# Seven block products per weight block, all by digits, in an fp32 three-block transformer kernel

### What is the reference?

```python
D_MODEL, SEQ, DEPTH, D_FF = 1024, 256, 2, 4096
...
        h = rmsnorm(x, norm_mlp[i])
        x = x + jnp.square(jax.nn.relu(h @ w_ff1[i])) @ w_ff2[i]
...
```

### What does the change do?

The seventh block product is taken by digits too: `DIGIT_SUMS` goes from 2 to 3, so that ScalarE copies and VectorE lowers `t_sums[2]` as well, VectorE makes the low part of the hidden block that this product reads (`last_low`), and TensorE does six fp32r matmuls in place of two fp32 ones per tile. ScalarE rectifies the next ff1 unit ahead of the copies of `t_sums[1]` and `t_sums[2]`. VectorE's operations stand in another order: between two sums of which one needs the other stand operations that need neither (the low part of the hidden sums, the low part of the second column half of the next ff1 tile, low parts of forms). The low parts of the column half and of the right half of a `w_ff2` tile come after the four sums and one more low part, and TensorE waits for three forms where it waited for one. In the first tile of an MLP two hidden units are rectified ahead of the copy of the hidden sums. GpSimd's second clearing waits for a later event.

```diff
-DIGIT_SUMS = 2
+DIGIT_SUMS = 3
 DIGIT_FORMS = 2 + DIGIT_SUMS
...
-    S_WIDTH = 256 * DIGIT_FORMS
+    S_WIDTH = 4 * 256
...
+    last_low = sig("last_low", LAST)
...
-                pe.wait_ge(form_lo.sem, st.at(form_lo, DIGIT_FORMS * m + 1))
+                pe.wait_ge(form_lo.sem, st.at(form_lo, DIGIT_FORMS * m + 2))
...
                 if not first:
-                    pe.wait_ge(form_lo.sem, st.at(form_lo, DIGIT_FORMS * m + 1))
+                    pe.wait_ge(form_lo.sem, st.at(form_lo, DIGIT_FORMS * m + 3))
                     for o, v in ((bank[4], 1), (bank[1], 0)):
                         for u in range(2):
                             mm(o, hid_hi[:, s + 2 * u + v, 0:P], w[:, u, v, 0:BANK], False, final and u == 1 and v == 0)
-                sh, sl, sums_ = s_hi[n % 2], s_lo[n % 2], s_sum[n % 2]
+                sh, sl = s_hi[n % 2], s_lo[n % 2]
 
                 def by_digits(o, form, hi, low, stop, signal):
                     for u in range(2):
@@ -793,22 +794,18 @@
                                  stop and u == 1, signal if u == 1 else None)
 
                 pe.wait_ge(s_low.sem, st.at(s_low, m + 1))
-                pe.wait_ge(form_lo.sem, st.at(form_lo, DIGIT_FORMS * m + 2))
+                pe.wait_ge(form_lo.sem, st.at(form_lo, DIGIT_FORMS * m + 3))
                 by_digits(bank[5], 2, right_hi[:, :, 1, :], w[:, :, 1, BANK:D], False, None)
                 by_digits(bank[7], 0, right_hi[:, :, 0, :], w[:, :, 0, BANK:D], final, form_used)
-                pe.wait_ge(form_lo.sem, st.at(form_lo, DIGIT_FORMS * m + 3))
                 by_digits(bank[3], 1, t_hi[0], t_lows[pre][0], final, form_used)
-                if DIGIT_SUMS > 1:
-                    pe.wait_ge(form_lo.sem, st.at(form_lo, DIGIT_FORMS * m + 4))
-                    by_digits(bank[2], 3, t_hi[1], t_lows[pre][1], final, form_used)
-                else:
-                    pe.wait_ge(t_summed.sem, st.at(t_summed, 4 * m + 3))
-                    for u in range(2):
-                        mm(bank[2], s_form(sums_, 3, u), t_sums[pre][1][:, u, :], first and u == 0, final and u == 1,
-                           form_used if u == 1 else None)
-                pe.wait_ge(t_summed.sem, st.at(t_summed, 4 * m + 4))
+                pe.wait_ge(form_lo.sem, st.at(form_lo, DIGIT_FORMS * m + 4))
+                by_digits(bank[2], 3, t_hi[1], t_lows[pre][1], final, form_used)
+                pe.wait_ge(last_low.sem, st.at(last_low, m + 1))
+                pe.wait_ge(form_lo.sem, st.at(form_lo, DIGIT_FORMS * m + 5))
                 for u in range(2):
-                    mm(bank[6], hid_f[:, s + 2 * u + 1, P:S], t_sums[pre][2][:, u, :], first and u == 0, False)
+                    f = s + 2 * u + 1
+                    products(bank[6], hid_hi[:, f, P:S], hid_lo[:, f, P:S], t_hi[2][:, u, :], t_lows[pre][2][:, u, :],
+                             first and u == 0, False, None)
...
-    def act_right_forms(st, act, tiles, pre, n):
+    def act_right_forms(st, act, tiles, pre, n, between):
 
         at, m = tiles.index(f"{pre}ff2.{n}"), seventh(pre, n)
         act.wait_ge(t_summed.sem, st.at(t_summed, 4 * m + 1))
@@ -1317,9 +1314,10 @@
         form_free(st, act, tiles, pre, n, 2)
         act.wait_ge(t_summed.sem, st.at(t_summed, 4 * m + 2))
         act.activation(right_hi, blocks(ring[at % RING][:, :])[:, :, :, BANK:D], ACT.Copy).then_inc(st.up(form_hi), 1)
-        if DIGIT_SUMS > 1:
-            act.wait_ge(t_summed.sem, st.at(t_summed, 4 * m + 3))
-            act.activation(t_hi[1], t_sums[pre][1], ACT.Copy).then_inc(st.up(form_hi), 1)
+        between()
+        for i in range(1, DIGIT_SUMS):
+            act.wait_ge(t_summed.sem, st.at(t_summed, 4 * m + 2 + i))
+            act.activation(t_hi[i], t_sums[pre][i], ACT.Copy).then_inc(st.up(form_hi), 1)
...
-            act_right_forms(st, act, tiles, pre, 0)
-            hidden(1)
+            act_right_forms(st, act, tiles, pre, 0, lambda: hidden(1))
         hidden(2)
+        hidden(3)
         act_hidden_forms(st, act, pre, 0)
-        hidden(3)
         act_split(st, act, tiles, splits, f"{pre}ff1.2")
         act_hidden_forms(st, act, pre, 1)
         act_column_forms(st, act, tiles, pre, 1)
-        act_right_forms(st, act, tiles, pre, 1)
+        act_right_forms(st, act, tiles, pre, 1, lambda: hidden(4))
         for n in range(2, LAST):
-            hidden(2 * n)
             act_split(st, act, tiles, splits, f"{pre}ff1.{n + 1}", (0,))
             hidden(2 * n + 1)
             act_split(st, act, tiles, splits, f"{pre}ff1.{n + 1}", (1,))
             act_hidden_forms(st, act, pre, n)
             act_column_forms(st, act, tiles, pre, n)
-            act_right_forms(st, act, tiles, pre, n)
-        hidden(2 * LAST)
+            act_right_forms(st, act, tiles, pre, n, lambda: hidden(2 * n + 2))
...
-    def dve_form_sums(st, dve, tiles, pre, n):
-
-        at = tiles.index(f"{pre}ff2.{n}")
-        w = blocks(ring[at % RING][:, :])
-        b11, b12, b21, b22 = (w[:, :, v, c * BANK:(c + 1) * BANK] for v in range(2) for c in range(2))
-        sums_ = ((t_sums[pre][0], b22, b12), (b12, b12, b11), (t_sums[pre][1], b22, b12), (t_sums[pre][2], b21, t_sums[pre][1]))
-        dve.wait_ge(tile_in[at % RING].sem, st.at(tile_in[at % RING], 16 * (at // RING + 1)))
-        for (o, a, b), nth in zip(sums_, (3, None, 4, 5)):
-            if nth:
-                form_free(st, dve, tiles, pre, n, nth)
-            dve.tensor_tensor(o, a, b, ALU.subtract).then_inc(st.up(t_summed), 1)
-            dve.wait_ge(st.last.sem, st.reached())
-
-    def dve_form_lows(st, dve, tiles, pre, n, which):
-
-        at, m = tiles.index(f"{pre}ff2.{n}"), seventh(pre, n)
-        w, lo = blocks(ring[at % RING][:, :]), blocks(w_lo[at % RING][:, :])
-        forms = [(1, lo[:, :, :, 0:BANK], w[:, :, :, 0:BANK], col_hi), (3, lo[:, :, :, BANK:D], w[:, :, :, BANK:D], right_hi)]
-        forms += [(2 * i + 2, t_lows[pre][i], t_sums[pre][i], t_hi[i]) for i in range(DIGIT_SUMS)]
-        for i in which:
-            nth, low, v, hi = forms[i]
-            dve.wait_ge(form_hi.sem, st.at(form_hi, DIGIT_FORMS * m + nth))
-            dve.tensor_tensor(low, v, hi.bitcast(F32), ALU.subtract).then_inc(st.up(form_lo), 1)
-
-    def dve_hidden_sums(st, dve, pre, n):
-
-        h = hid_f[:, 4 * (n % 2):4 * (n % 2) + 4, :].rearrange("p (u v) t -> p u v t", v=2)
+    def dve_hidden_parts(st, dve, pre, n):
+
+        s = 4 * (n % 2)
+        h = hid_f[:, s:s + 4, :].rearrange("p (u v) t -> p u v t", v=2)
         a11, a12, a21, a22 = (h[:, :, v, t * P:(t + 1) * P] for t in range(TT) for v in range(2))
         s1, s3, s4, s2 = (s_form(s_sum[n % 2], i) for i in range(4))
         dve.wait_ge(hid_hi_ready.sem, st.at(hid_hi_ready, FB // 2 * mlp_nth(pre) + 2 * n + 2))
         dve.tensor_tensor(s1, a21, a22, ALU.add).then_inc(st.up(dve_step), 1)
+        first_sum = st.reached()
         dve.tensor_tensor(s3, a11, a21, ALU.subtract).then_inc(st.up(dve_step), 1)
-        dve.wait_ge(st.last.sem, st.reached())
+        dve.wait_ge(dve_step.sem, first_sum)
         dve.tensor_tensor(s2, s1, a11, ALU.subtract).then_inc(st.up(dve_step), 1)
-        dve.wait_ge(st.last.sem, st.reached())
+        second_sum = st.reached()
+        hi, lo, h = (v[:, s:s + 4, :].rearrange("p (u v) t -> p u v t", v=2)[:, :, 1, P:S] for v in (hid_hi, hid_lo, hid_f))
+        dve.tensor_tensor(lo, h, hi.bitcast(F32), ALU.subtract).then_inc(st.up(last_low), 1)
+        dve.wait_ge(dve_step.sem, second_sum)
         dve.tensor_tensor(s4, a12, s2, ALU.subtract).then_inc(st.up(s_summed), 1)
-        dve.wait_ge(st.last.sem, st.reached())
-
-    def dve_hidden_first(st, dve, pre, n):
-
-        s = 4 * (n % 2)
+        dve.wait_ge(s_summed.sem, st.at(s_summed, seventh(pre, n) + 1))
         hi, lo, h = (v[:, s:s + 4, 0:P] for v in (hid_hi, hid_lo, hid_f))
-        dve.wait_ge(hid_hi_ready.sem, st.at(hid_hi_ready, FB // 2 * mlp_nth(pre) + 2 * n + 2))
         dve.tensor_tensor(lo, h, hi.bitcast(F32), ALU.subtract).then_inc(st.up(hid_lo_ready, 2), 2)
+
+    def dve_forms(st, dve, tiles, pre, n, after_first, after_second, after_columns):
+
+        at, m = tiles.index(f"{pre}ff2.{n}"), seventh(pre, n)
+        w, low = blocks(ring[at % RING][:, :]), blocks(w_lo[at % RING][:, :])
+        b11, b12, b21, b22 = (w[:, :, v, c * BANK:(c + 1) * BANK] for v in range(2) for c in range(2))
+        t1, t2, t4 = t_sums[pre]
+
+        def lower(nth, o, v, hi):
+            dve.wait_ge(form_hi.sem, st.at(form_hi, DIGIT_FORMS * m + nth))
+            dve.tensor_tensor(o, v, hi.bitcast(F32), ALU.subtract).then_inc(st.up(form_lo), 1)
+
+        dve.wait_ge(tile_in[at % RING].sem, st.at(tile_in[at % RING], 16 * (at // RING + 1)))
+        form_free(st, dve, tiles, pre, n, 3)
+        dve.tensor_tensor(t1, b22, b12, ALU.subtract).then_inc(st.up(t_summed), 1)
+        after_first()
+        dve.wait_ge(t_summed.sem, st.at(t_summed, 4 * m + 1))
```

(56 more changed lines are left out.)

### What does the profiler show before the change?

The page is one execution under the profiler, slowest core; times in us unless marked ns, Lnnn a source line. Parts: engine busy times, 40 slices in busy tenths (PEclk is TensorE's granted clock), DMA queues, the critical chain, the costliest instruction groups (busy, mean ns, idle before and its releaser), DMA issues.

```text
span 1446.2 us, 20133 instructions
## 1 busy us (share of the span) xinstructions
PE 1413.2 (98%) x8416; PEld 1187.1 (82%) x8416; DVE 1092.1 (76%) x1326; ACT 815.5 (56%) x998; POOL 289.4 (20%) x109
## 2 busy tenths in 40 slices
PE   7999999999999999999999999999999999999997
PEld 5788888888877788888889788588888888888886
DVE  5337667989952465759999769878988857589988
ACT  4565636666445563646657356656666326277662
POOL 4598150000028695310000000000000005000000
PEclk9999999999999999999999999999999999999999
DMA  8833336555536642445756443405565453155551
GB/s 306 302 123 122 137 129 221 204 203 195 186 137 236 220 143 89 157 169 203 231 182 195 172 155 110 143 29 205 204 220 188 151 203 117 46 206 212 207 194 69
DMA packets 121226, 250.28 MB, mean 173 GB/s; under 512 B 15040, under 2 KB 27056, under 8 KB 121008
## 3 DMA queue, kind: packets, MB, share of 16 engines
q1 hardware_dynamic: 120872, 248.90, 49.0%
q10 hardware_dynamic: 264, 0.10, 0.0%
HBM read 247.94 MB, written 1.05 MB: 172 GB/s over the span
## 4 chain that ended last, share of the span: by engine, by line
PE 79%; DVE 11%; ACT 5%; DMA 2%; issue 1%; POOL 1%; DVEq 0%; ACTq 0%
PE psum L522 75%; PE psum L529 4%; DVE w_lo L1283 2%; POOL w_lo L1283 1%; DVE w_lo L1290 1%; DVE w_lo L1393 1%; ACT w_hi_big L1319 1%; DVE big L1381 1%; DMA ring<-in_w_ff 1%; DVE x L1462 1%; DMA ring<-in_mlp_w 1%; DVE ring L1381 1%; ACT s_hi L1327 1%; DVE big L2962 1%; ACT w_hi_tmp L1253 1%
## 5 line engine op out<-in xcount | busy, mean ns | idle before, releaser
L522 PE MATMUL psum<-ht_hi,w_lo 128*128 128x256 f32 x960 | 279.7, 292 | 6.2 <-ACT work L1337 4.8
L522 PE MATMUL psum<-w_lo,ht_hi 128*128 128x512 f32 (+1 forms) x576 | 222.5, 390 | 0.9 <-DVE w_lo L1283 0.9
L522 PEld LDWEIGHTS psum<-ht_hi,w_lo 128*128 128x128 f32 x960 | 180.0, 188 | 16.6 <-issue 15.4
L522 PEld LDWEIGHTS psum<-w_lo,ht_hi 128*128 128x128 f32 x576 | 108.4, 188 | 22.4 <-DVE w_lo L1283 1.7
L522 PE MATMUL psum<-ht_lo,w_hi_tmp 128*128 128x256 f32 x448 | 125.1, 279 | 0.0
L522 PE MATMUL psum<-ht_lo,w_hi_rows 128*128 128x256 f32 x448 | 125.0, 279 | 0.0
L522 PE MATMUL psum<-ht_hi,w_hi_tmp 128*128 128x256 f32 x448 | 124.8, 279 | 0.0
L522 PE MATMUL psum<-ht_hi,w_hi_rows 128*128 128x256 f32 x448 | 124.8, 279 | 0.0
L1283 POOL TENSOR_TENSOR w_lo<-ring,w_hi_work 128x2048 fp32r<-128x2048 f32 x12 | 57.5, 4791 | 250.9 <-ACT w_hi_work L1263 250.9
L1310 ACT ACTIVATE w_hi_work<-ring 128x2048 fp32r<-128x2048 f32 x28 | 53.6, 1914 | 76.4 <-DMA ring<-in_w_ff 40.1
L522 PEld LDWEIGHTS psum<-ht_lo,w_hi_tmp 128*128 128x128 f32 x448 | 85.3, 190 | 5.8 <-issue 5.7
(11 more groups left out here) (443 smaller groups left out, 3931.6 us busy)
## 6 DMA issues: line engine op xcount, KB each, us to landing
ring<-in_w_ff SPq DMA_DIRECT2D x32, 2048.0 KB, 8.1
ring<-in_mlp_w SPq DMA_DIRECT2D x32, 2048.0 KB, 8.5
ring<-in_w_in SPq DMA_DIRECT2D x19, 2048.0 KB, 7.9
ring<-in_w_out SPq DMA_DIRECT2D x4, 2048.0 KB, 7.7
ring<-in_w_ple_gate SPq DMA_DIRECT2D x4, 2048.0 KB, 7.8
ring<-in_sb_ssm_w_in SPq DMA_DIRECT2D x4, 2048.0 KB, 8.2
ring<-in_dsa_w_in SPq DMA_DIRECT2D x3, 2048.0 KB, 7.9
ring<-in_w_up_nsa SPq DMA_DIRECT2D x2, 2048.0 KB, 7.9
```

Of the source, the lines that this page charges most:

```text
L522: ins = pe.matmul(o, lhsT, rhs, start=start, stop=stop)
```

### How long did it take before?

| what | value |
|---|---|
| time before, median of 2 runs | 1456.29 us (1449.23 to 1463.35) |
| the profiled execution: its own time, its span | 1447.95 us, 1446.2 us |
| PE busy | 1413.2 us (98%) |
| DVE busy | 1092.1 us (76%) |
| ACT busy | 815.5 us (56%) |
| POOL busy | 289.4 us (20%) |
| the chain that ended last, by engine | PE 79%, DVE 11%, ACT 5%, DMA 2% |
| granted TensorE clock | 0.9 or more of full speed in every slice |
| HBM read | 247.94 MB |

### Did it help?

Slower: a run takes 0.78% more time than it did.

| | before | after |
|---|---|---|
| median | 1449.19 us (41 runs) | 1461.33 us (42 runs) |
| lowest and highest | 1446.99, 1465.52 us | 1457.13, 1477.05 us |
| the profiled execution: time, span | 1447.95, 1446.2 us | 1460.79, 1458.8 us |
| PE busy | 1413.2 us (98%) | 1413.1 us (97%) |
| DVE busy | 1092.1 us (76%) | 1116.5 us (77%) |

The ratio after to before is 1.0078, interval 1.0058 to 1.0097: the change costs about 12 us.

A forecast was written before the change was run, and what follows sets the result against it. TensorE was taken to bound the kernel, without gaps in the MLPs' steady steps. Saving 8.7 us less 5 us of new waits took about 4 us off 1448 to 1456: 1447 us, range 1433 to 1461.

The forecast's parts named there:

- The saving on TensorE: Per MLP tile, six fp32r matmuls (1.40 us) replace the fp32 product (about 1.71 us): 0.31 us less, 8.7 us over 28 tiles.
- The chain from the landing of a tile to the third low part: VectorE's nine operations ahead of the low parts TensorE awaits in each step: 14.2 us less overlap, 13.4 us.
- the slack of 5 us: Over 5 us between a tile's landing and TensorE's need of its low parts, said to be gone, so late tiles delay TensorE.
- What this costs in the steps: TensorE's waits after late tiles: 0.1 to 0.3 us per tile, 5 us in all.
- The first step that failed: Each MLP's first tile: VectorE's later right-hand and hidden low parts give back what the earlier rectifier takes from a 7.3 us wait.
- The second step that failed: Across the MLP steps: a wait of TensorE in one step loosens the next, so waits were put at 5 us in all.
- The rival named in the forecast: Most steps: late tiles, TensorE waits about 0.8 us each, 22 us against 8.7 saved, 1468 us; no separate chance given.

### Why was the prediction wrong?

The forecast was 1447 us (1433 to 1461), 2 us under the kernel before; measured were 1461.33 us against 1449.19, ratio 1.0078. The range was missed by 0.3 us and the direction outright. The sum itself (8.7 us saved, 5 given back) was taken off 1448 to 1456 us, the latter the middle of two runs 14 us apart; off the measured 1449 it gives 1445.

The main cause: the change puts work of VectorE that does not need the ff2 tile (the low part of the hidden sums, 1.2 us, and a column half of the next ff1 tile, 2.3 us) behind the wait for that tile, and in each MLP's first tile it puts the low part of the hidden sums last. TensorE, which in the MLPs had waited for the rectifier alone (7.3 us), then waits for VectorE at three places, 17.1 us in all, and behind some of these waits its granted clock falls to the lower level (in the two profiles of this kernel two and three times, some 1.7 us each). With the old places put back and the seventh product still by digits, the kernel took 1439.3 to 1441.5 us beside a kernel before of 1446.9 to 1449.1, at a ratio of 0.9891, and 21 us less than the kernel as changed. So with the digits in place the new order gave away 21 us, and the digits in the old order gain 8. The new order without the digits cost only 5.5 us (1453.2 to 1454.4 us): it becomes dear together with the low parts that the digits add behind the landing.

Point by point:

- The saving on TensorE was said to be 0.31 us per tile, 8.7 us in all. Right: the six matmuls take 1.41 us where the fp32 product took 1.71, and with the old order the kernel gains about 8 us.
- The chain from the landing of a tile to the third low part was put at 13.4 us, with the slack of 5 us gone. Right: the trace shows 13.5 us, and TensorE waits up to 1.1 us there. What this costs in the steps was put at 5 us. It is about 6: the 20 steady tiles should have saved 6.2 us and saved 0.1.
- The first step that failed: the low parts that come later in the first tile of each MLP were said to give back just what the earlier rectifier gains, by an estimate with no row behind it. The rectifier gained 5.3 us; this term was too small. TensorE's wait for the low part of the hidden sums is 2.0 us in each of the four MLPs. Putting ScalarE's copy of the sums ahead of the fourth rectifier and VectorE's low part of them ahead of two others took that wait away, and the kernel fell to 1450.5 to 1453.0 us (one run 1457.2), 9 to 10 us less, more than the 7.8 us of the waits alone; one of these waits had a stretch at a granted clock of 0.54 behind it in the profile.
- The second step that failed is one that the sum had no term for: "as a wait in one step loosens the next" treats the delay as healed at once. In the steps the price came out near, 6 us for 5. At the end of an MLP it doesn't hold: what is moved behind the last landing is a backlog, and VectorE has no idle time in which to work it off. It works from 363.6 to 394.7 us without a gap, so its new `x` comes 1.4 us later than before (393.28 against 391.87) while TensorE comes 1.0 us sooner, and TensorE waits 2.4 us for it, with a lower clock behind one of two such waits. The stretches between the MLPs are 8.4 us longer in all, of which 1.7 us are a lower clock behind a wait that both kernels have. With the old places in the seventh tile alone the kernel took 1455.33 us against 1461.46 beside it, 6.1 us less. With them in all six later tiles it took 1441.8 to 1446.2 us, 18 us less.
- The rival named in the forecast, late tiles and a wait of 0.8 us in most steps, 22 us against 8.7, had the right direction and the wrong place: TensorE waits 4.5 us for these low parts in nine steps, and most of the loss lies at the two ends of the MLP. Its 1468 us started from about 1455; from the measured 1449 it would have been 1462.5, and that this is close to 1461.33 is luck.
- No term of the forecast allowed for TensorE's clock. In the profile of this kernel three stretches at 0.54 to 0.66 took an estimated 5 us (1.7 us each), and the profile before has none until its last microseconds.

The Trainium skill ("TensorE: Matmul & The Clock Gate", in the table at its head, on queue depth) says that VectorE's queue is strictly first in, first out. The trace agrees: VectorE idled 1.25 us for a tile while the low part of the hidden sums, which did not need it and whose input had been ready for 1.0 us, stood next in its queue.

What stays open: the first tile put back saves 9 to 10 us, the six later tiles 18, and both together 21, not 28. Part of that lies in the rectifier: TensorE's wait for it is 3.9 and 2.0 us with one of the two put back and 5.7 with both. The rest was not tried. That the clock fell behind one wait of 2.0 us and not behind three others of the same length, and behind other waits in the next profile of the same kernel, is seen and not explained; one profile of the kernel before is too few to say how often it falls there. The earlier rectifier was not run alone; the profile shows its wait shrink from 7.3 to 2.0 us. Nor were ScalarE's copy and VectorE's low part of the hidden sums moved one at a time.

### What carries over to other kernels?

To hide the latency between dependent operations, take the independent ones from work that has to be done in any case behind the same wait; pulling work across a wait for a transfer turns idle time of the engine into a backlog behind it. An engine at 76% can be the limit at the edges of a stage: sum its work from the last landing to the first thing that the next stage needs from it. When a change combines a saving and a reordering, cost them apart and together: here the saving alone gained 8 us, the reordering alone cost 5.5, and both cost 12.

### What did the runs show of the hardware?

A gap of 1.9 to 2.7 us in TensorE's work was at times followed by some 4 us at a granted clock of 0.54 to 0.66, in which matmuls of 512 columns start 0.43 us apart and not 0.23, so that a wait of 2.0 us cost 3.7. Two profiles of one kernel show it behind different waits. Gaps of 1.0 us near the place of the `s_lo` wait, before the change, were followed by a clock of 1.00. And the gain from interleaving is small: two dependent sums start 1.26 us apart and two independent ones 1.14, so that it saves 0.12 us an operation, against the 3.5 us of work that it moved across the wait.
